# First adaLN modulation computed in two column halves, first-norm squares summed per token tile, constants loaded in parts

## The chip, the cores and the metric

The kernel runs on one core of one Trainium2 chip. The metric is the device time of one execution in microseconds (us). Before the change the median of 3 runs is 1749.76 us (1749.06 to 1752.15). A difference of about 0.2%, 3.5 us, is what a timing of this kernel can tell from none.

## The reference, cut to what matters

A two-layer diffusion backbone over 512 latent tokens and 128 context tokens, width 1024, all in float32. `x` is split in two streams, latents (conditioned by `c`) and context (conditioned by `c_ctx`), which share all weights.

```
def rmsnorm(x, g):
    y = x * lax.rsqrt(jnp.mean(x * x, axis=-1, keepdims=True) + EPS)
    return y * g

def layer(x, cond, lp, ...):                       # twice
    mod = silu(cond) @ lp['w_ada'] + lp['b_ada']   # (1024) @ (1024, 6144)
    sh1, sc1, g1, sh2, sc2, g2 = jnp.split(mod, 6)
    h = rmsnorm(x, lp['norm1']) * (1 + sc1) + sh1  # the first norm
    proj = h @ lp['w_in']
    ...                                            # conv, three attentions
    x = x + g1 * (y @ lp['w_out'])
    h = rmsnorm(x, lp['norm2']) * (1 + sc2) + sh2  # the second norm
    u = conv3(h @ lp['w_up'], lp['conv_ff'])
    x = x + g2 * ((silu(ua) * ub) @ lp['w_down'])
```

The outputs are the final RMSNorm of both streams and the context stream's keys and values.

## The kernel before, in words

Every engine has its own instruction list, written out by hand, and the lists meet at counting semaphores (`wait_ge`, `then_inc`). An engine runs its list strictly in order, so a waiting instruction holds all behind it. SyncE (SP) issues all DMAs, also in one list.

`X` holds the tokens transposed: 128 partitions by 8 feature tiles (`t` or `k`, 0 to 7) by 644 columns (512 latents, 128 context tokens, 4 of padding). The tokens come in as five token tiles of 128 (`XIN`); TensorE (PE) transposes them into PSUM, eight transposes a tile, and VectorE (DVE) copies them to `X`.

The first norm of a layer goes like this. ScalarE (ACT) squares each feature tile of `X` into `SQ`; DVE adds them up in `SUM` (all but the last); PE multiplies `SUM`, and then the last `SQ`, as the stationary operand by a column of ones, five matmuls each, one column wide (`first_sums`, `last_sums`); DVE turns the sums to means, GpSimd (POOL) raises them to -0.5 (`norm_root`), and PE spreads the roots over the partitions (`spread_roots`, five matmuls). DVE multiplies `X` by them (`normalise`, giving `XN`).

The shift and the scale of the first norm are columns 0 to 2047 of `mod`. They take 16 "items" (`x`), each a 512 KB block of `w_ada` of 128 rows by 1024 columns, staged in `AS0` (layer 0; ten slots, so that items from 10 on wait for a slot) or in `BS_D`, `BS_H`, `BS_N` (layer 1). PE multiplies the condition (`CT`, 32 columns) with each item in four matmuls of 256 columns (`ada_products`). Items 0 to 7 give the shift, 8 to 15 the scale. ACT copies each result to `R` (`first_move`), PE transposes it (`ada_rows`), DVE adds the bias (`modulation`, into `MOD`), and when both are there makes the gain `AB` (`gains`), which releases `mod_ok`.

Then, per feature tile `t`, ACT writes `HF` = `XN` * `AB` + `MOD` and rounds it to `H_hi` (`modulate`), DVE writes the rest `H_lo` (`norm_rest`). This split lets PE do float32 products as three rounded ones. Weights are split alike: ACT writes `W_hi` (`item`), POOL `W_lo` (`low`). The first projection chunk has four weight items, `s` = 0 to 3, each for two feature tiles `k`: 2 x 5 token tiles x 3 products = 30 matmuls of 512 columns. On ACT, `W_hi` of item 0 stands ahead of the eight `modulate` steps, of item 1 behind the second, and of items 2 and 3 behind the eighth. A weight item can be used by PE once POOL has written its `W_lo`.

The second norm has the same steps, with the squares made as the output projection finishes; there ACT writes `W_hi` of the third up-projection item behind `modulate` of `t` = 4.

The feature tiles are independent: tile `t` of `HF` needs only columns `128 t` to `128 t + 127` of the shift and of the scale.

Of the kernel before, what the change touches and what calls it, by code (L numbers as in the profile page):

```python
# [313 lines left out]
def backbone_program(nc, x_prompt, x_sample, cache_mla_ckv, cache_mla_kpe, cache_gqa_k, cache_gqa_v,  # L314
# [5 lines left out]
    with ctx:  # L320
# [57 lines left out]
        b = ExitStack()  # L378
        GC = sb("GC", [P, 2, T], F32, b)
# [59 lines left out]
        const_in, c_in, f_in, mask_ok = sem("const_in"), sem("c_in"), sem("f_in"), sem("mask_ok")  # L439
# [39 lines left out]
        def staged(l, x):  # L479

            if l == 0:
                return AS0[:, x % NAS, :], as_in[x % NAS], 16 * (x // NAS + 1)
            return (BS_D[:, x, :] if x < 2 else BS_H[:, x - 2, :] if x < 12 else BS_N[:, x - 12, :]), bs_in[x], 16
# [187 lines left out]
        def _(sp):  # L671
            sp.dma_start(K[:, :], consts).then_inc(const_in, 16)
# [3 lines left out]
            sp.dma_start(CR[0:8, :], c.rearrange("a (k p) -> (a k) p", p=P)).then_inc(c_in, 16)  # L676
            sp.dma_start(CR[8:16, :], c_ctx.rearrange("(k p) -> k p", p=P)).then_inc(c_in, 16)
# [27 lines left out]
            def stage_ada(l, x):  # L705
# [4 lines left out]
                sp.dma_start(rows, ada_src(l, x)).then_inc(landed_, 16)  # L710

            for l in range(DEPTH):
# [36 lines left out]
                if l == 0:  # L749
                    vectors()  # L750
                    for x in range(8 * ADA_A):
                        stage_ada(0, x)
                for r in range(NATTADA + NPROJ + NOUT):
# [27 lines left out]
                    if l and r == RAW - 1:  # L781
                        vectors()
                    if r == RAW:
# [42 lines left out]
                if l + 1 < DEPTH:  # L826

                    for x in range(NBS):
                        if x == 2:
                            sp.wait_ge(w_used, l * NW + (SPL + NW - 4))  # L830
                        if x == 12:
                            sp.wait_ge(x_pre, (l + 1) * KT)
# [14 lines left out]
        def _(pool):  # L847
# [6 lines left out]
            pool.wait_ge(const_in, 16)  # L854
# [14 lines left out]
            for l in range(DEPTH):  # L869
# [6 lines left out]
                for s in range(10, NPROJ):  # L876
                    item(l, s)
                rope_queries(nc.gpsimd, pool, l, 1)
# [23 lines left out]
        def _(act):  # L902
            def copy(dst, src):
# [6 lines left out]
                                 ACT.Silu).then_inc(c_silu, 1)  # L910

# [9 lines left out]
            def square(N, t):  # L921
                if t >= 2:
                    act.wait_ge(ss_add, N * 6 + max(t - 2, 1))
# [22 lines left out]
            def first_move(l, sc):  # L946

                act.wait_ge(aw_used, l * (8 * ADA_A) + 8 * sc + 8)
                if sc:
                    act.wait_ge(ada_tr, l * 3 + sc)  # L950
                copy(R[:, :], PS[:, sc, 0:256]).then_inc(ada_ev, 1)

            for l in range(DEPTH):
                act.wait_ge(x_fin, l * KT + 1)
                for t in range(4):
                    act.wait_ge(x_fin, l * KT + (t + 1))
# [1207 lines left out]
```

## Time and profile before

| | |
|---|---|
| median of 3 runs | 1749.76 us |
| the profiled execution's own time | 1751.95 us |
| its span, first to last instruction | 1749.9 us |
| mean granted TensorE clock | 0.984 of full |
| PE busy | 1676.6 us, 96% of the span |
| DVE, ACT, POOL busy | 57%, 34%, 31% |
| chain of work that ended last | PE 85%, ACT 6%, DVE 4%, issue 2%, POOL 1%, DMA 1% |

The chain of work is read backwards from the last instruction, at each step to what released it. PE holds 85% of it, so nearly all of the span is PE working through its list, and the rest stands at a few places where PE waits for the other engines: the start, the first norm of each layer, and the second norm of each layer.

### The profile page before, as it was taken

Reading aid. Unit: us, or ns where it says so; the run is one execution under the profiler, and the core shown is the slowest. Engines: PE = TensorE matmul, PEld = TensorE weight load, DVE = VectorE, ACT = ScalarE, POOL = GpSimd, SP = SyncE. Lnnn points to the kernel's source line nnn. Section 1 sums busy time; section 2 is a strip of 40 time slices with the busy share of each in tenths; the row PEclk is TensorE's granted clock in tenths of the full one; section 3 lists DMA queues with packets and bytes.
Section 4 is the critical chain, followed back from the end, with each engine's and each line's share of the span. In section 5 each row is a group of like instructions: output and inputs, shape, how many; then the busy total and the mean of one; then the engine's idle time right before and its main releaser. Section 6 shows DMA issues by size and latency. Waiting matters only on the chain.

```text
span 1749.9 us, 29736 instructions
## 1 busy us (share of the span) xinstructions
PE 1676.6 (96%) x11742; PEld 1515.1 (87%) x11742; DVE 995.9 (57%) x1604; ACT 596.0 (34%) x1101; POOL 543.3 (31%) x297
## 2 busy tenths in 40 slices
PE   6999988999999999999989999899999999999998
PEld 4888555798999999999968965568899999999997
DVE  4365455336766666666842844541476666666675
ACT  3423444425322222222352234453342222222224
POOL 0454010222433333344324510112233333333332
PEclk8999999999999999999989999999999999999999
DMA  8322520241222222222712335004112222222221
GB/s 315 105 84 69 183 83 1 69 137 49 73 77 80 72 72 72 72 72 73 267 48 85 97 124 151 24 13 157 49 61 73 79 77 72 72 72 76 80 73 61
DMA packets 148448, 156.16 MB, mean 89 GB/s; under 512 B 8280, under 2 KB 118404, under 8 KB 148356
## 3 DMA queue, kind: packets, MB, share of 16 engines
q1 hardware_dynamic: 148356, 154.87, 28.1%
q8 instruction: 66, 1.08, 0.2%
q14 instruction: 26, 0.21, 0.0%
HBM read 151.54 MB, written 3.31 MB: 88 GB/s over the span
## 4 chain that ended last, share of the span: by engine, by line
PE 85%; ACT 6%; DVE 4%; issue 2%; POOL 1%; DMA 1%; SPq 1%; ACTq 0%; DVEq 0%
PE PS L1165 80%; PE PS L1169 4%; ACT HF L932 2%; ACT PT L904 1%; POOL SS L874 1%; DMA AS<-in_w_ada_dram 1%; ACT PR L1038 1%; ACT H_hi L904 1%; POOL W_lo L858 1%; ACT W_hi L904 0%; DVE CF L2002 0%; DVE X L1763 0%; DVE CF L2005 0%; DVE H_lo L1737 0%; DVE HO L1948 0%
## 5 line engine op out<-in xcount | busy, mean ns | idle before, releaser
L858 POOL TENSOR_TENSOR W_lo<-RW,W_hi 128x1024 fp32r<-128x1024 f32 (+1 forms) x184 | 482.8, 2633 | 923.8 <-ACT W_hi L904 923.8
L1165 PE MATMUL PS<-H_hi,W_hi 128*128 128x384 f32 x1856 | 577.7, 311 | 9.7 <-DVE H_lo L1737 5.4
L1165 PE MATMUL PS<-H_hi,W_lo 128*128 128x384 f32 x1856 | 577.7, 311 | 0.0
L1165 PE MATMUL PS<-H_lo,W_hi 128*128 128x384 f32 x1856 | 577.4, 311 | 0.0
L1165 PEld LDWEIGHTS PS<-H_hi,W_hi 128*128 128x128 f32 x1856 | 353.0, 190 | 12.1 <-issue 10.1
L1165 PEld LDWEIGHTS PS<-H_hi,W_lo 128*128 128x128 f32 x1856 | 351.5, 189 | 0.0
L1165 PEld LDWEIGHTS PS<-H_lo,W_hi 128*128 128x128 f32 x1856 | 351.4, 189 | 0.1
L904 ACT ACTIVATE W_hi<-RW 128x1024 fp32r<-128x1024 f32 (+1 forms) x184 | 191.3, 1047 | 105.0 <-PE PS L1165 105.0
L1165 PE MATMUL PS<-G_hi,W_hi 128*128 128x384 f32 x704 | 218.7, 311 | 2.2 <-DVE G_lo L2015 2.2
L1165 PE MATMUL PS<-G_lo,W_hi 128*128 128x384 f32 x704 | 218.1, 310 | 0.0
L1165 PE MATMUL PS<-G_hi,W_lo 128*128 128x384 f32 x704 | 217.9, 310 | 0.0
L904 ACT ACTIVATE U<-PS 128x384 f32<-128x384 f32 (+1 forms) x176 | 67.3, 435 | 385.5 <-PE PS L1165 385.1
L2005 DVE SCALAR_TENSOR_TENSOR CF<-U,VT,CF 128x644 f32<-128x644 f32 x88 | 191.1, 2171 | 10.2 <-DVE CF L2002 2.4
L2000 DVE TENSOR_SCALAR CF<-U,VT 128x644 f32<-128x644 f32 x88 | 52.9, 601 | 240.2 <-ACT U L904 239.8
L2002 DVE SCALAR_TENSOR_TENSOR CF<-U,VT,CF 128x644 f32<-128x644 f32 x88 | 134.1, 1524 | 10.9 <-DVE CF L2000 3.7
L2028 DVE TENSOR_TENSOR DN<-PS,DN 128x384 f32<-128x384 f32 (+1 forms) x288 | 121.0, 480 | 26.1 <-PE PS L1165 26.1
L1165 PEld LDWEIGHTS PS<-G_hi,W_hi 128*128 128x128 f32 x704 | 132.9, 189 | 2.6 <-DVE G_lo L2015 2.6
L1165 PEld LDWEIGHTS PS<-G_hi,W_lo 128*128 128x128 f32 x704 | 133.7, 190 | 0.0
L1165 PEld LDWEIGHTS PS<-G_lo,W_hi 128*128 128x128 f32 x704 | 132.6, 188 | 0.0
L904 ACT ACTIVATE G_hi<-CF 128x644 fp32r<-128x644 f32 x44 | 32.7, 744 | 237.5 <-DVE CF L2011 237.5
L1165 PE MATMUL PS<-W_hi,H_hi 128*128 128x512 f32 (+1 forms) x240 | 91.4, 381 | 8.8 <-DVE H_lo L1737 7.4
L904 ACT ACTIVATE PT<-PS 128x512 f32<-128x512 f32 (+1 forms) x102 | 53.8, 577 | 112.1 <-PE PS L1169 107.9
(195 smaller groups left out, 1891.0 us busy)
## 6 DMA issues: line engine op xcount, KB each, us to landing
RW<-in_w_up_dram SPq DMA_DIRECT2D x88, 512.0 KB, 3.7
RW<-in_w_ada_dram SPq DMA_DIRECT2D x48, 512.0 KB, 4.0
RW<-in_w_down_dram SPq DMA_DIRECT2D x44, 512.0 KB, 3.6
RW<-in_w_in_dram SPq DMA_DIRECT2D x28, 512.0 KB, 3.7
AS<-in_w_ada_dram SPq DMA_DIRECT2D x16, 512.0 KB, 11.6
GS<-in_w_ada_dram SPq DMA_DIRECT2D x14, 512.0 KB, 6.9
BS_H<-in_w_ada_dram SPq DMA_DIRECT2D x10, 512.0 KB, 10.0
RW<-in_w_out_dram SPq DMA_DIRECT2D x32, 128.0 KB, 2.8
```

The lines of the kernel that those rows point to most:

```text
L858: nc.gpsimd.tensor_tensor(W_lo[:, slot, 0:width], RW[:, raw, 0:width], W_hi[:, slot, 0:width].bitcast(F32), ALU.subtract).then_inc(w_lo, 1)
L874: nc.gpsimd.tensor_tensor(SS[:, 1, 0:40], SS[:, 0, 0:40], K[:, K_MH:K_MH + 40], ALU.pow).then_inc(hp, 1)
L904: return nc.scalar.activation(dst, src, ACT.Copy)
L932: nc.scalar.activation(HF[:, t % 2, c0:c1], XN[:, t % 2, c0:c1], ACT.Identity, bias=MOD[:, 24 * w + t, cond:cond + 1], scale=AB[:, w, t, c ...
L1038: nc.scalar.activation(prob_ap(step, u), score_ap(step, u), ACT.Exp, bias=stat(step, 0, u), scale=scale, accum_out=stat(step, 1, u)).then_ ...
L1165: return nc.tensor.matmul(out, lhsT, rhs, start=start, stop=stop, skip_group_check=True)
L1169: return nc.tensor.transpose(out, in_, K[0:n, K_ID:K_ID + n])
L2000: v.tensor_scalar(CF[:, ch, s, :], U[:, ch, s, 0:T], column(0), None, ALU.mult).then_inc(cv_own, 1)
L2002: v.scalar_tensor_tensor(CF[:, ch, s, :], U[:, ch, s, 1:T + 1], column(1), CF[:, ch, s, :], ALU.mult, ALU.add).then_inc(cv_own, 1)
L2005: v.scalar_tensor_tensor(CF[:, ch, s, :], U[:, ch, s, 2:T + 2], column(2), CF[:, ch, s, :], ALU.mult, ALU.add).then_inc(cv_done, 1)
L2028: ins = v.tensor_tensor(out, src, out, ALU.add)
```

## The change

In words, part by part:

1. The 16 items are cut another way. An item is now 256 rows by 512 columns, still 512 KB, with `h` = x // 8 the column half, `sc` = x // 4 % 2 shift or scale, and x % 4 the block of rows. Items 0 to 7 give shift and scale of feature tiles 0 to 3, items 8 to 15 those of tiles 4 to 7. Each takes eight matmuls of 128 columns (`first_products`) in place of four of 256.
2. DVE makes `MOD` and `AB` per half (`first_modulation`), the second half in the midst of `norm_rest`, ahead of `t` = 4. ACT copies `R` of the second half and waits for `mod_ok` again ahead of `modulate` of `t` = 4.
3. PE has items 8 to 15 in layer 0 behind the 30 matmuls of weight item 0, in layer 1 ahead of them. In both layers the transposes of the second half stand behind weight item 0.
4. In layer 0, ACT squares a whole token tile at a time (`SQ_X`, 128 x 1024), and PE sums it with eight one-column matmuls that accumulate in one column (`token_sums`), between the transposes of the token tiles. DVE's adds into `SUM` go away there. Layer 1 and the second norms keep the old way.
5. In layer 1, PE does items 0 to 3 ahead of the sums and 4 to 7 behind them, and `spread_roots` behind item 7.
6. The constants are loaded in five parts: the identity first, the ones and the -0.5s behind the first token tile, masks and rotary tables behind the 16 items. The condition vectors are loaded ahead of the tokens, and PE waits for their SiLU ahead of the first transpose. SP has items 8 to 15 of layer 0 behind the first three weight loads. DVE arranges the masks behind the first norm.
7. `normalise` of `t` = 1 stands behind the first half's modulation.
8. In the second norm of each layer, ACT writes `W_hi` of the third up-projection item behind the square of `t` = 6, no longer behind `modulate` of `t` = 4.

The diff, cut to what the text speaks of:

```
@@ sync (SP)
-            sp.dma_start(K[:, :], consts).then_inc(const_in, 16)
+            constant(K_ID, K_ID + P, const_in)
+            sp.dma_start(CR[0:8, :], c.rearrange("a (k p) -> (a k) p", p=P)).then_inc(c_in, 16)
+            sp.dma_start(CR[8:16, :], c_ctx.rearrange("(k p) -> k p", p=P)).then_inc(c_in, 16)
             for i in range(TT):
                 src = x_sample[0, P * i:P * (i + 1), :] if i < QT else x_prompt[0, :, :]
                 sp.dma_start(XIN[:, i, :], src).then_inc(x_in[i], 16)
+                if i == 0:
+                    constant(K_ONE, K_ONE + P, ones_in)
+                    constant(K_MH, K_N, ones_in)
...
-                    for x in range(8 * ADA_A):
+                    for x in range(8):
                         stage_ada(0, x)
...
+                    elif r == RAW - 1:
+                        for x in range(8, 16):
+                            stage_ada(0, x)
+                        constant(K_MASK, K_ONE, rest_in)
+                        constant(K_SEL, K_MH, rest_in)
@@ scalar (ACT)
+            for i in range(TT):
+                ...
+                nc.scalar.activation(SQ_X[:, i % 2, :, :], X[:, :, TILE0[i]:TILE0[i] + P], ACT.Square).then_inc(sq_x, 1)
...
                 first_move(l, 0)
-                first_move(l, 1)
                 item(l, 0)
-                act.wait_ge(mod_ok, l * 2 + 1)
                 for t in range(KT):
+                    if t == 4:
+                        first_move(l, 1)
+                    if t % 4 == 0:
+                        act.wait_ge(mod_ok, l * 3 + 1 + t // 4)
                     modulate(l * 2, 0, t)
                     if t == 1:
                         item(l, 1)
...
                     if t == KT - 2:
                         item(l, NPROJ + NOUT + 1)
+                        item(l, NPROJ + NOUT + 2)
                 for t in range(KT):
                     modulate(l * 2 + 1, 1, t)
-                    if t == 4:
-                        item(l, NPROJ + NOUT + 2)
@@ tensor (PE)
+            pe.wait_ge(c_in, 32)
+            tr(PS[:, 6, 0:16], CR[:, :]).then_inc(c_tr, 1)
+
+            def token_sums(i):
+                pe.wait_ge(sq_x, i + 1)
+                pe.wait_ge(ones_in, 32)
+                for t in range(KT):
+                    ins = mm(PS[:, 6, 256 + i:257 + i], SQ_X[:, i % 2, t, :], ONES[:, 0:1], t == 0, t == KT - 1)
+                ...
+            pe.wait_ge(c_silu, 1)
             for i in range(TT):
...
+                if i:
+                    token_sums(i - 1)
+            token_sums(QT)
...
+            def first_products(l, x):
+                rows, landed_, value = staged(l, x)
+                pe.wait_ge(landed_, value)
+                h, sc, kp = x // 8, x // 4 % 2, x % 4
+                for kk in range(2):
+                    for g in range(4):
+                        ins = mm(PS[32 * g:32 * g + 32, 7 * h, P * sc:P * (sc + 1)], CT[:, 2 * kp + kk, :],
+                                 rows[:, 512 * kk + P * g:512 * kk + P * (g + 1)],
+                                 kp == 0 and kk == 0, kp == 3 and kk == 1)
+                ins.then_inc(aw_used, 1)
...
-                for x in range(8 * ADA_A):
+                for x in range(8):
+                    first_products(l, x)
+                    if l and x == 1:
                         pe.wait_ge(x_fin, l * KT + 6)
                         vector_rows()
+                    if l and x == 3:
                         first_sums(l * 2)
                         last_sums(l * 2)
+                spread_roots(l * 2)
+                ada_rows(l * 6, PS[:, 2, :]).then_inc(ada_tr, 1)
+                def late_products():
+                    for x in range(8, 16):
+                        first_products(l, x)
+                if l:
+                    late_products()
...
                     ins.then_inc(w_used, 1)
+                    if s == 0:
+                        if l == 0:
+                            late_products()
+                        pe.wait_ge(ada_ev, l * 6 + 2)
+                        rows_of(PS[:, 7, 256:512], R).then_inc(ada_tr, 1)
```

PE's list at the start of layer 0 (K is the constants, for transposes the identity and for sums the ones; NS the roots; R a row of `mod`). Before:

```order
L1169 MATMUL PS<-K,XIN 128x128 x40
L1169 MATMUL PS<-K,CR 128x16
L1169 MATMUL PS<-K,FR 128x8
...
L1165 MATMUL PS<-AS,CT 32x256 x36
L1165 MATMUL PS<-K,SUM 128x1 x5
L1165 MATMUL PS<-K,SQ 128x1 x5
L1165 MATMUL PS<-AS,CT 32x256 x12
L1165 MATMUL PS<-K,NS 128x128 x5
L1165 MATMUL PS<-AS,CT 32x256 x4
L1169 MATMUL PS<-K,R 128x128 x2
L1165 MATMUL PS<-AS,CT 32x256 x12
```

PE's list at the same place, now:

```order
L1196 MATMUL PS<-K,CR 128x16
L1196 MATMUL PS<-K,XIN 128x128 x16
L1192 MATMUL PS<-K,SQ_X 128x1 x8
L1196 MATMUL PS<-K,XIN 128x128 x8
...
L1192 MATMUL PS<-K,SQ_X 128x1 x16
L1196 MATMUL PS<-K,FR 128x8
...
L1192 MATMUL PS<-AS,CT 32x128 x64
L1192 MATMUL PS<-K,NS 128x128 x5
L1196 MATMUL PS<-K,R 128x128 x2
L1192 MATMUL PS<-W_hi,H_hi 128x512
```

At the first "..." the rows of eight sums and eight transposes repeat for the third and fourth token tile. The ten one-column sums, which stood between the items, are now 40 and stand among the transposes; of the items only half (64 matmuls of 128 columns) stand ahead of the first product, and the other 64 with the second pair of R's transposes follow 30 products later.

ACT's list in the first norm, from `modulate` of `t` = 3 on. Before:

```order
L932 ACTIVATE HF<-XN,MOD,AB 128x512
L932 ACTIVATE HF<-XN,MOD,AB 128x128
L904 ACTIVATE H_hi<-HF 128x644
L932 ACTIVATE HF<-XN,MOD,AB 128x512
L932 ACTIVATE HF<-XN,MOD,AB 128x128
L904 ACTIVATE H_hi<-HF 128x644
```

ACT's list there, now:

```order
L962 ACTIVATE HF<-XN,MOD,AB 128x512
L962 ACTIVATE HF<-XN,MOD,AB 128x128
L925 ACTIVATE H_hi<-HF 128x644
L925 ACTIVATE R<-PS 128x256
L962 ACTIVATE HF<-XN,MOD,AB 128x512
L962 ACTIVATE HF<-XN,MOD,AB 128x128
L925 ACTIVATE H_hi<-HF 128x644
```

The copy of the second half's R, which waits for item 15, now stands between `t` = 3 and `t` = 4, and `modulate` of `t` = 4 to 7 and `W_hi` of weight items 2 and 3 are queued behind it.

ACT's list in the second norm, around the last squares. Before:

```order
L924 ACTIVATE SQ<-X 128x644 x3
L904 ACTIVATE W_hi<-RW 128x1024
L924 ACTIVATE SQ<-X 128x644
L932 ACTIVATE HF<-XN,MOD,AB 128x512
L932 ACTIVATE HF<-XN,MOD,AB 128x128
L904 ACTIVATE H_hi<-HF 128x644
```

ACT's list there, now:

```order
L954 ACTIVATE SQ<-X 128x644 x3
L925 ACTIVATE W_hi<-RW 128x1024 x2
L954 ACTIVATE SQ<-X 128x644
L962 ACTIVATE HF<-XN,MOD,AB 128x512
L962 ACTIVATE HF<-XN,MOD,AB 128x128
L925 ACTIVATE H_hi<-HF 128x644
```

The second `W_hi` there is the one that stood behind `modulate` of `t` = 4.

## Rows read from the trace of the kernel before

**Rows 1.** Chain that ended last, first norm of layer 0: start us, us, what.

```profile
11.62 12.88 DMA AS<-in_w_ada_dram
...
39.10 1.21 ACT HF L932 x2
...
47.86 1.22 ACT HF L932 x2
...
55.36 1.05 ACT W_hi L904
...
58.93 31.64 PE PS L1165 x168
```

**Rows 2.** PE in order of time, 5 to 46 us: start us, us, operation.

```profile
13.59 0.23 PE L1169 MATMUL PS<-K,CR 16*128 16x16 f32 x1
...
15.44 0.28 PE L1169 MATMUL PS<-K,VR 70*128 70x70 f32 x1 [1.56 <-ACT CT L909]
...
25.55 2.29 PE L1165 MATMUL PS<-K,SUM 128*128 128x1 f32 x10
...
29.91 2.79 PE L1165 MATMUL PS<-AS,CT 128*32 128x256 f32 x24
...
38.20 0.44 PE L1169 MATMUL PS<-K,R 128*128 128x128 f32 x2 [0.50 <-ACT R L904]
42.35 0.76 PE L1165 MATMUL PS<-W_hi,H_hi 128*128 128x512 f32 x1 [3.71 <-DVE H_lo L1737]
```

**Rows 3.** DVE's copies of transposed tokens, 9 to 12 us.

```profile
9.54 0.69 DVE L1674 COPY X<-PS 128x512 f32<-128x512 f32 x1 [0.16 <-PE PS L1169]
10.39 0.69 DVE L1674 COPY X<-PS 128x512 f32<-128x512 f32 x1 [0.16 <-PE PS L1169]
```

**Rows 4.** Stretches: us, busy PE (x) PEld, DVE, ACT, POOL, PE clock, DMA.

```profile
9.00:11.00 2.00, 2.00 (x11) 2.00 (x10) 1.68 (x3) 0.00 (x0) 0.00 (x0) 1.00 1.01 401
12.00:13.60 1.60, 1.60 (x17) 1.43 (x15) 1.60 (x3) 0.00 (x0) 0.00 (x0) 1.00 1.02 330
...
25.00:30.00 5.00, 5.00 (x32) 4.43 (x28) 0.17 (x1) 0.00 (x0) 0.00 (x0) 0.50 1.03 410
...
42.40:45.60 3.20, 3.20 (x8) 2.52 (x9) 2.19 (x5) 3.17 (x5) 1.64 (x1) 0.50 0.67 175
45.80:48.00 2.20, 2.20 (x11) 1.75 (x11) 2.20 (x4) 1.92 (x4) 0.54 (x1) 1.00 0.10 24
```

**Rows 5.** The page's DMA issues: line, count, KB each, median us to landing.

```profile
RW<-in_w_out_dram SPq DMA_DIRECT2D x32, 128.0 KB, 2.8
```

**Rows 6.** PE in order of time, first norm of layer 1.

```profile
878.06 1.07 PE L1165 MATMUL PS<-BS_D,CT 128*32 128x256 f32 x16
...
880.09 1.28 PE L1165 MATMUL PS<-K,SUM 128*128 128x1 f32 x10 [0.96 <-DVE SUM L1706]
...
885.44 1.38 PE L1165 MATMUL PS<-K,NS 128*128 128x128 f32 x10
```

**Rows 7.** Stretches of the first norm of layer 1.

```profile
880.00:882.00 2.00, 1.91 (x17) 1.91 (x18) 0.23 (x4) 0.07 (x1) 0.00 (x0) 1.00 0.00 0
882.00:885.00 3.00, 3.00 (x29) 1.69 (x28) 0.17 (x1) 0.00 (x0) 1.17 (x1) 0.50 0.00 0
...
897.50:902.40 4.90, 4.79 (x11) 3.80 (x12) 3.71 (x7) 4.84 (x8) 2.38 (x1) 0.50 0.46 123
```

**Rows 8.** Chain that ended last, first norm of layer 1.

```profile
894.36 1.21 ACT HF L932 x2
...
914.20 31.60 PE PS L1165 x168
```

**Rows 9.** Chain that ended last, second norm of layer 1.

```profile
1268.93 1.05 ACT W_hi L904
...
1271.87 1.27 DVE H_lo L1737
...
1273.18 5.70 PE PS L1165 x36
```

More of the change, by code:

```diff
@@ L378, in backbone_program @@
         b = ExitStack()
+        SQ_X = sb("SQ_X", [P, 2, KT, P], F32, b)
+        b.close()
+        b = ExitStack()
         GC = sb("GC", [P, 2, T], F32, b)
@@ L826, in _ @@
                 if l + 1 < DEPTH:
[L828 to L832, printed above, removed]
+                    for x in (10, 11):
+                        stage_ada(l + 1, x)
+                    sp.wait_ge(w_used, l * NW + (SPL + NW - 4))
+                    for x in range(10):
+                        stage_ada(l + 1, x)
+                    sp.wait_ge(x_pre, (l + 1) * KT)
+                    for x in range(12, NBS):
                         stage_ada(l + 1, x)
@@ L910, in _ @@
                                  ACT.Silu).then_inc(c_silu, 1)
+            for i in range(TT):
+                if i < QT:
+                    act.wait_ge(x_ev, 2 * i + 2)
+                else:
+                    act.wait_ge(x_fin, KT)
+                if i >= 2:
+                    act.wait_ge(sq_x_used, i - 1)
+                nc.scalar.activation(SQ_X[:, i % 2, :, :], X[:, :, TILE0[i]:TILE0[i] + P], ACT.Square).then_inc(sq_x, 1)
+            act.wait_ge(ones_in, 32)
             def split_hi(slot, raw, value, used, width):
@@ L944, in ada_move, with first_move @@
                 copy(R[:, :], PS[:, 7, 0:256]).then_inc(ada_ev, 1)
[L946 to L951, printed above, removed]
-            for l in range(DEPTH):
-                act.wait_ge(x_fin, l * KT + 1)
-                for t in range(4):
-                    act.wait_ge(x_fin, l * KT + (t + 1))
-                    square(l * 2, t)
-                for t in range(4, KT):
+            def first_move(l, h):
+                act.wait_ge(aw_used, l * (8 * ADA_A) + 8 * h + 8)
+                if h:
+                    act.wait_ge(ada_tr, l * 3 + h)
+                copy(R[:, :], PS[:, 7 * h, 0:256]).then_inc(ada_ev, 1)
+            for l in range(DEPTH):
+                for t in range(KT if l else 0):
                     act.wait_ge(x_fin, l * KT + (t + 1))
@@ L1172, in _ @@
             pe.wait_ge(const_in, 16)
+            pe.wait_ge(c_in, 32)
[5 more added lines that the diff above has]
+                    ins = mm(PS[:, 6, 256 + i:257 + i], SQ_X[:, i % 2, t, :], ONES[:, 0:1], t == 0, t == KT - 1)
+                if i < TT - 1:
+                    ins.then_inc(sq_x_used, 1)
+                else:
+                    ins.then_inc(st_mm, 2)
+            pe.wait_ge(c_silu, 1)
             for i in range(TT):
@@ L1721, in norm_start @@
                 roots(N)
-                for t in range(2):
-                    normalise(N, t)
+                normalise(N, 0)
             def normalise(N, t):
@@ L1732, in normalise, with norm_rest @@
                                 ALU.mult).then_inc(xn, 1)
-            def norm_rest(N):
+            def norm_rest(N, middle=None):
+                normalise(N, 1)
                 for t in range(KT):
+                    if t == 4 and middle:
+                        middle()
                     dve.wait_ge(h_hi, N * KT + (t + 1))
@@ L1778, in _ @@
                 own = Chain(dve, dve_own, l * DVE_OWN)
-                if l == 0:
-                    for t in range(1, KT - 1):
-                        add_square(0, t)
                 norm_start(l * 2)
                 dve.wait_ge(v_ev, l + 1)
-                for sc in range(ADA_A):
-                    dve.wait_ge(ada_tr, l * 3 + sc + 1)
-                    modulation(sc, PS[:, 2 + 2 * sc, 0:256]).then_inc(mod_raw, 1)
-                gains(l, 0)
-                norm_rest(l * 2)
+                first_modulation(l, 0)
+                norm_rest(l * 2, lambda: first_modulation(l, 1))
+                if l == 0:
+                    arrange_masks()
                 dve.wait_ge(pj_ev, l * NPJ + 5)
```

89 lines of the change are left out of this document (47 added, 42 removed).

## The prediction

> **What bounds the kernel now.** I read the shares by engine first: PE is busy for 96% of the span and holds 85% of the chain that ended last, so a change pays only where PE waits or runs at half clock. Then the chain through the first norms, PE's instructions in order of time there, and the stretches with their granted clock.
>
> In layer 0, PE works through the items as they land; item 8 lands at 24.5 us [rows 1], and from 25.55 on PE is behind its own list: ten one-column sums, items, spread roots, R's transposes. ACT's first `HF` is at 39.10 [rows 1], the first product at 42.35 [rows 2]. From there two lists run side by side: PE does weight items 0 and 1 (60 products), ACT does eight `modulate` steps and then `W_hi` of weight item 2 at 55.36, POOL its `W_lo`, and PE starts that item at 58.93 [rows 1]. From then on PE runs without a break, so the start of weight item 2 is the mark by which I measure: what moves it moves the end. ACT's side needs 58.93 - 39.10 = 19.83 us from the first `HF` to the mark, and 58.93 - 47.86 = 11.07 us from `HF` of `t` = 4. In layer 1 it is the same: 894.36 to 914.20, 19.84 us [rows 8]. So before, both sides meet at the mark with little to spare.
>
> In the second norm, ACT's `W_hi` between `t` = 4 and `t` = 5 delays `H_lo` of `t` = 5, for which PE waits until 1273.18 [rows 9].
>
> **What the clock does.** Between 9 and 11 us the column of the granted clock says 1.00 [rows 4], but four transposes take 10.39 - 9.54 = 0.85 us [rows 3], 0.213 each, and at 12 us some 17 start in 1.6 us [rows 4], half of that. So the first transposes ran at 1.2 GHz, whatever that column says, and the rise came after some 4 us in which PE did nothing else. From 25 to 30 us PE is busy all the time, mostly with one-column sums, and the granted clock stays at 0.50 [rows 4]. In layer 1 the sums ran at 1.00 between 880 and 882, and then the clock fell to 0.50 [rows 7].
>
> The Trainium skill ("TensorE: Matmul & The Clock Gate", Part 1, What's actually happening) states the same for a start: the throttled clock is the default, and activity releases it. By that rule the trace agrees, the paces above being 2 to 1; by the printed 1.00 alone, a sum would cost 0.11 us at the start and not 0.218, which is the first rival below.
>
> **Part by part, layer 0.**
>
> *Start.* PE waits for the identity, the conditions and their SiLU ahead of the first transpose. The third DMA is issued at some 1.6 us by the pace of SP's list; small transfers land 2.8 us after issue [rows 5], so 4.4; from the transposed conditions to PE's next instruction it took 15.44 - 13.59 = 1.85 [rows 2]. First transpose at 6.3, taken between 5.5 and 7.
>
> *Sums.* 40 one-column matmuls in place of 10. Ten of these showed as 20 records (10 for SUM, 10 for SQ) in 29.91 - 25.55 = 4.36 us, 0.218 each at half clock [rows 2]. Now 80 records: 17.4 us. The 40 transposes at 0.213 are 8.5. Since each group of eight transposes is followed by 3.5 us of sums, I let the clock stay at half throughout. With 0.2 of waiting for the first square this ends at 6.3 + 17.4 + 8.5 + 0.2 = 32.4. Bounds: all at full clock, half of it, 13 us; with one stretch at full clock after the first 16 transposes, some 3.5 less than 25.9. The DMAs don't hide this: item 7 landed one item ahead of 24.5, about 23.2, and now some 1.8 us earlier (the 0.72 MB of constants held back, at the 401 to 410 GB/s of [rows 4]), so that PE comes to it late by more than 10 us.
>
> *Then* FR, the wait for its copy and four small transposes, 1.3: 33.7. Eight items: 0.93 each at half clock [rows 2], 1.07 / 2 = 0.53 at full [rows 6]; the same columns in twice as many matmuls, for which I add nothing (at most 0.4 each). Dense work again, so three at half and five at full clock: 5.4, to 39.1. Spread roots 1.4 at full [rows 6]: 40.5. To ACT's first `HF` 1.5 (0.9 from R's transposes to `HF` before [rows 1, 2], 0.6 because DVE's first `normalise` now stands in front): 42.0. First product 3.25 later, as before: 45.3, against 42.35.
>
> *The second half.* PE does 30 products; after an idle stretch of some 4 us the clock was half for the first eight [rows 4], 3.4 us, then 22 at 0.235 (11 rows in 2.2 us at 1.00, the first of them begun before [rows 4]), 8.6 in all: 53.9. Then items 8 to 15, 8 x 0.53 = 4.3: 58.2. They have landed: SP's list waits at item 10 until PE has done item 0, near 34.6, and six items at 1.3 us each are in by some 46; if not, each us late is a us lost. ACT's copy of R (0.5) and the same 0.9 as above: `HF` of `t` = 4 at 59.6. Behind that wait ACT has four `modulate` steps and `W_hi` of item 2, POOL its `W_lo`: 11.07 us. The mark falls at 70.7, 11.7 later than before. The gain of needing only eight items is paid back here, because ACT's last four steps now start after PE's first weight item plus eight items, and not in its shadow.
>
> *Half clock again.* PE finishes weight item 1 at about 59.1 + 7.1 = 66.2 and is idle for 4.5 us. After idle stretches of this kind PE ran at 0.50 for 3.2 us at 42.4 [rows 4] and for 4.9 at 897.5 [rows 7], half of which is lost: 1.6 to 2.5, I take 2.0. Layer 0: +13.7.
>
> **Layer 1.** Items 0 to 3 take 2.1 from 878.06 [rows 6], the vectors' transposes 0.6: the sums start at 880.8 instead of 880.09, take 2.3 at full clock, items 4 to 7 another 2.1 (POOL's root is hidden beneath), spread roots 1.4: 886.6. `HF` at 888.1, 6.3 earlier than 894.36. PE's items 8 to 15 end at 891.3, as `H_lo` comes; 30 products at 0.235 without a break, so at full clock, to 898.4; then 0.9 and 11.07: the mark at 910.4, 3.8 earlier than 914.20. Of the 6.3 us, 2.5 are lost to waiting for the second half. PE is idle for 4.9 us ahead of the mark, and starts it at half clock: 2.0 back. Layer 1: -1.8. Bounds: if the clock falls behind the sums as before [rows 7], some 3 us of it go; if the restart is cheap, -3.5.
>
> **Second norms.** ACT's `W_hi` (1.05) goes from between `t` = 4 and 5 to between the last two squares, where ACT waits for DVE's residual anyway; POOL's `W_lo` no longer runs beside DVE's `H_lo` of `t` = 5, which took 1.27. `H_lo` of `t` = 5 comes 1.05 to 1.5 earlier, and PE's last three tiles follow at ACT's pace, as close as before. I take 1.4 in each layer, -2.8; at least 0, where the moved `W_hi` delays the last square.
>
> **At nothing.** DVE's removed adds and its mask copies (beside PE's products), ACT's squares, POOL's later wait for the tables (long landed): cover is PE's list in each case.
>
> **Sum.** 13.7 - 1.8 - 2.8 = +9.1. The profiled execution took 1751.95 (span 1749.9 and 2.05 around it), so it would take 1761.0; it lay 2.2 above the median of 1749.76, which becomes 1758.9.
>
> **Rivals.**
> 1. *PE's clock is full at the start.* If the sums and transposes among the tokens go at 0.11 each, they take 13 us and end at 19.6; then item 7 at 21.5 sets the pace, the first product comes at 28.2, the second half's `HF` at 42.4, the mark at 53.5, 5.4 earlier. Total -5.4 + 2.0 - 1.8 - 2.8 = -8.0: 1741.8. This is the case on the other side, and it decides at the end of the sums: below about 23 us the change is not slower. For it speaks the printed 1.00, against it the pace of the transposes and the sums at 0.50. 10%.
> 2. *PE stays at half clock into weight item 0.* The eight items and the products behind them then go at 1.2 GHz: items +2.0, spread +1.4, 30 products at 0.43 +4.3, late items +3.2: +20, 1770. For it: before, the clock stayed at half through the whole stretch of sums and items from 25 to 30 us; against it: eight dense products at 0.50 were followed by 1.00 at 45.8 [rows 4]. 12%.
> 3. *The clock rises on the first 16 transposes and again soon,* so that about half of the sums go at full clock, and the restarts are cheap: +0 to +4, near 1752. 12%.
>
> **How the numbers follow.** My forecast, with its own range of 1753 to 1765 (the first product of layer 0 some 3.5 us earlier or later, layer 1 between -3.5 and +0.5, the second norms between -2.8 and 0), has 66%; the rivals have 10, 12 and 12%. What can be told from no change is 0.2%, 3.5 us. Slower by more: most of the forecast, rival 2, a little of rival 3: 0.76; within it 0.12; faster 0.12. The range of 8 in 10 is 1750 to 1767, which leaves out rival 1 and the better half of rival 2.
>
> **What would show it.** In PE's time line of layer 0, 80 records of SQ_X at about 0.22 us each, ending near 32 us; first product near 45; ACT's second copy of R near 58 and a wait of `HF` for it; a wait of PE of 4 to 5 us for `W_lo` at weight item 2, with a granted clock of 0.50 behind it; the mark near 70.7 in layer 0 and near 910.4 plus the shift of layer 0 in layer 1. In the second norms no `W_hi` stands between `HF` of `t` = 4 and 5, and PE starts the last three tiles some 1.4 us sooner after the first `HF`. It would be wrong if the sums show at 0.11, or if PE finds `W_lo` of item 2 ready.

## The result and the profile after

The changed kernel takes 1764.97 us (median of 4 runs, 1764.53 to 1765.58), beside it the kernel before 1749.41. The ratio on record is 1.0078, 95% interval 1.0066 to 1.0090; the two medians, of four runs each, lie 15.6 us apart, which is 0.89% and the upper end of that interval. Against all 24 runs of before that stood beside the first experiments (median 1749.76) it is 15.2 us. Forecast were 1758.9, 9.1 us slower, with a range of 1750 to 1767. The direction and the mechanism came out; the size was 6 us short, and 3.7 of these hang on a place that the prediction never looked at.

The profiled execution after took 1764.53 (span 1762.7, granted clock 0.987), 12.6 more than the profiled one before. That one lay 2.2 above its median, this one 0.4 below: this is the rest of the 15.2.

First the chain of waits in layer 0 of the changed kernel (start us, us, what), which answers to [rows 1].

```profile
42.52 1.21 ACT HF L962 x2
...
45.50 13.05 PE PS L1192 x158
...
59.90 1.21 ACT HF L962 x2
...
67.39 1.05 ACT W_hi L925
...
68.51 2.36 POOL W_lo L878
...
70.91 29.22 PE PS L1192 x144
```

The first `HF` comes at 42.52 instead of 39.10, `HF` of `t` = 4 at 59.90 instead of 47.86, the mark at 70.91 instead of 58.93. From `HF` of `t` = 4 to the mark it is 11.01 us, 11.07 before: the same steps, started later.

PE in order of time in layer 0 (start us, us, operation, in brackets the wait), against [rows 2]:

```profile
8.47 1.97 PE L1196 MATMUL PS<-K,XIN 128*128 128x128 f32 x8 [1.21 <-DMA XIN<-in_x_sample_dram]
10.23 3.41 PE L1192 MATMUL PS<-K,SQ_X 128*128 128x1 f32 x16
...
25.27 6.83 PE L1192 MATMUL PS<-K,SQ_X 128*128 128x1 f32 x32
...
33.45 5.20 PE L1192 MATMUL PS<-AS,CT 128*32 128x128 f32 x128
38.57 1.38 PE L1192 MATMUL PS<-K,NS 128*128 128x128 f32 x10
...
45.50 0.76 PE L1192 MATMUL PS<-W_hi,H_hi 128*128 128x512 f32 x1 [5.33 <-DVE H_lo L1808]
...
54.80 3.70 PE L1192 MATMUL PS<-AS,CT 128*32 128x128 f32 x128
...
70.91 0.80 PE L1192 MATMUL PS<-W_hi,H_hi 128*128 128x512 f32 x1 [4.48 <-POOL W_lo L878]
```

The sums stand in groups of 16 records at 3.41 us, 0.213 each, and end at 32.0; from 8.47 on PE works without a gap. Then stretches of PE (us, length, busy, granted clock, DMA):

```profile
10.20:13.40 3.20, 3.20 (x18) 1.00 1.00 313
...
46.00:50.00 4.00, 4.00 (x11) 0.50 0.72 263
50.00:52.00 2.00, 2.00 (x10) 0.94 0.52 125
72.00:74.00 2.00, 2.00 (x6) 0.50 0.93 281
74.00:76.00 2.00, 2.00 (x10) 0.97 0.72 148
```

In the first stretch the column says 1.00, and yet the sums take 0.213 us each, as they did with 0.50 in the column before (0.218). The trace's first record of the clock is a rise to full at 36.6 us; ahead of it there is none, and the column shows 1.00 all the same. There the column does not tell the pace; the duration of a known operation does. Behind each idle stretch (45.50, 70.91) PE runs at half clock.

The chain in layer 1's first norm, against [rows 8]:

```profile
892.14 8.15 PE PS L1192 x126
...
901.72 1.21 ACT HF L962 x2
...
912.58 1.21 ACT HF L962 x2
...
921.19 2.35 POOL W_lo L878
...
923.58 6.46 PE PS L1192 x20
```

How much later the same instruction starts in after than in before, place by place, shows where a change gains and loses time. This difference is called the offset below:

| place (start of) | before | after | later by | forecast |
|---|---|---|---|---|
| mark, layer 0 | 58.93 | 70.91 | 11.98 | 11.7 |
| first square sums of the projections (HS), layer 0 | 73.88 | 87.36 | 13.48 | 13.7 |
| first SUM of the second norm, layer 0 | 370.42 | 382.79 | 12.37 | 13.7 |
| first XN, second norm of layer 0 | 402.87 | 416.59 | 13.72 | 13.7 |
| memset of DN behind that norm | 421.12 | 433.52 | 12.40 | 12.3 |
| first HF, layer 1 | 894.36 | 901.72 | 7.36 | 6.0 |
| mark, layer 1 | 914.20 | 923.58 | 9.38 | 8.5 |
| HS, layer 1 | 929.11 | 940.08 | 10.97 | 10.5 |
| memset of DN behind layer 1's second norm | 1276.88 | 1286.21 | 9.33 | 9.1 |
| first OUT, at the end | 1739.81 | 1752.82 | 13.01 | 9.1 |

Up to 1286 us the forecast is followed to within 1.4 us at every place. Between there and the end 3.7 us are lost, in a piece of code that the diff doesn't touch: the first pairs of layer 1's up-projection. VectorE there in the changed kernel, and below it GpSimd:

```profile
1332.54 0.56 DVE L2075 TENSOR_SCALAR CF<-U,VT 128x644 f32<-128x644 f32 x1 [1.93 <-ACT U L925]
1333.24 2.91 DVE L2077 SCALAR_TENSOR_TENSOR CF<-U,VT,CF 128x644 f32<-128x644 f32 x1
1336.30 2.79 DVE L2080 SCALAR_TENSOR_TENSOR CF<-U,VT,CF 128x644 f32<-128x644 f32 x1
1339.01 3.26 DVE L2103 TENSOR_TENSOR DN<-PS,DN 128x384 f32<-128x384 f32 x8
```

```profile
1333.06 5.33 POOL L878 TENSOR_TENSOR W_lo<-RW,W_hi 128x1024 fp32r<-128x1024 f32 x2 [4.91 <-ACT W_hi L925]
```

The convolution's second step (1333.24) starts 0.18 us behind GpSimd's `W_lo` (1333.06) and takes 2.91 us, where it takes 0.89 alone. So the adds into DN come late (1339.01), PE waits 1.9 us for them, and its clock falls:

```profile
1338.00:1340.00 2.00, 0.09 (x2) 1.00 0.41 123
1340.00:1342.00 2.00, 2.00 (x9) 0.61 0.83 244
1342.00:1344.00 2.00, 2.00 (x10) 0.53 0.00 0
```

1.9 us of waiting and 0.39 x 2 + 0.47 x 2 = 1.7 at the lower clock make 3.6.

### The profile page after: what moved, and what is told of

The parts are those of the page before. It is cut to its first block, busy times and chain, and to the rows that moved or that the text cites. A ratio compares the mean times of both kernels' runs of the same rounds, so it can differ in the third digit from the quotient of the medians.

```text
span 1762.7 us, 30360 instructions
## 1 busy us (share of the span) xinstructions
PE 1688.9 (96%) x12058; PEld 1537.6 (87%) x12058; DVE 995.9 (56%) x1599; ACT 595.5 (34%) x1098; POOL 542.7 (31%) x297
## 4 chain that ended last, share of the span: by engine, by line
PE 63%; issue 20%; POOL 9%; ACT 4%; DVE 3%; DMA 0%; POOLq 0%; SPq 0%; DVEq 0%; ACTq 0%
PE PS L1192 58%; POOL W_lo L878 8%; PE PS L1196 5%; ACT PT L925 1%; ACT HF L962 1%; POOL SS L894 1%; ACT PR L1066 1%; ACT H_hi L925 0%; DMA XIN<-in_x_sample_dram 0%; ACT PMM L925 0%; DVE HO L2022 0%; DVE CF L2077 0%; DVE X L1841 0%; DVE HS L1873 0%; ACT HO L925 0%
```

## The experiments

The times of before differ a little from one set to the next (medians 1749.76, 1749.31 and 1750.21); each ratio is to the runs beside it.

**Sums by ScalarE.** The 80 one-column sums go off PE: ScalarE squares the token tile as it landed and accumulates its rows in the same instruction.

```
-    nc.scalar.activation(SQ_X[:, i % 2, :, :], X[:, :, TILE0[i]:TILE0[i] + P], ACT.Square)
+    nc.scalar.activation(SQ_X[:, i % 2, :, :]..., XIN[:, i, :], ACT.Square, accum_out=NS[:, 0, i:i + 1])
-    token_sums(i - 1)        # PE
```

> The changed kernel without TensorE's 80 one-column sums: ScalarE squares each token tile as it landed (XIN, tokens on the partitions) and accumulates the row sums in the same instruction. Theory (the 80 sums at half clock, 80 x 0.21 = 17 us among the transposes, are what makes layer 0 late): PE's transposes end near 15 us, item 7 lands near 21.5 and sets the pace, then 6.9 us as now from the end of the items to the first product: 28.4 instead of 45.50. The mark (start of weight item 2 in layer 0) moves from 70.91 to about 54, and the time from 1764.97 to about 1748. Rival (the loss of layer 0 is in the second half's wait ahead of weight item 2, not at the start): the mark stays behind 66 us, and the time at 1760 or more. Second rival (the late items do not land in time once the first half is early): first product near 28, but PE waits for items 10 to 15 after weight item 0, mark near 60.

Measured: 1751.3 us (10 runs, 1750.41 to 1753.96), ratio to before 1.0016 (1.0006 to 1.0025): 13.7 less than the changed kernel. PE in order of time:

```profile
8.04 5.81 PE L1194 MATMUL PS<-K,XIN 128*128 128x128 f32 x32 [0.70 <-DMA XIN<-in_x_sample_dram]
...
24.45 1.08 PE L1190 MATMUL PS<-AS,CT 128*32 128x128 f32 x16 [0.32 <-DMA AS<-in_w_ada_dram]
...
32.39 0.77 PE L1190 MATMUL PS<-W_hi,H_hi 128*128 128x512 f32 x1 [3.99 <-DVE H_lo L1804]
```

The transposes end at 13.8, item 7 lands at 24.4 (not 21.5), and the first product comes at 32.39, 13.1 earlier; the mark moves from 70.91 to 57.39. The first product and the mark come 4.0 and 3.4 us later than said, mostly because item 7 lands 2.9 later. The theory holds: the sums were the loss of layer 0's start, and with them gone PE waits up to 0.7 us for each item, so the DMA sets the pace. The rivals fall: the mark lies well ahead of 66, and PE waits for none of items 8 to 15. The transposes show the clock too: 32 of them with no sums between take 5.81 us, 0.18 each; in the changed kernel eight take 10.23 - 8.47 = 1.76, 0.22 each.

**The old sums in layer 0**, ten on PE behind item 7, VectorE adding the squares again; halves and loads as changed.

```
-                    if l and x == 3:
+                    if x == (3 if l else 7):
                         first_sums(l * 2)
```

> The changed kernel with the first norm's sums in layer 0 as they were before (ScalarE squares feature tiles, VectorE adds them, PE does ten one-column sums, here behind item 7); the halves and all else stay. Theory: ten sums at half clock take 4.4 us once, behind item 7 at some 21.5 us; roots and spread 2; first product near 32, mark near 57.5, time near 1751. Rival (the clock, not the number of sums, is what counts: without them PE is idle between transposes and items and runs at half clock into weight item 0): first product near 36, mark near 66, time near 1760.

Measured: 1754.12 us (1752.74 to 1757.32), ratio 1.0024 (1.0014 to 1.0034). The first product comes at 38.35, later than the theory (32) and its rival (36) had it; the mark, at 64.08, and the time lie between the two:

```profile
25.55 2.30 PE L1184 MATMUL PS<-K,SUM 128*128 128x1 f32 x10
27.71 2.27 PE L1184 MATMUL PS<-K,SQ 128*128 128x1 f32 x10
31.63 2.50 PE L1184 MATMUL PS<-K,NS 128*128 128x128 f32 x10 [1.65 <-POOL NS L886]
```

Twenty records of sums at half clock take 4.4 us as said. But between 18 and 23 us PE, waiting for items, worked 1.9 us of 5, and from 23.2 to 43.7 us its granted clock was 0.50, so the spread roots take 2.50 instead of 1.38. Both theory and rival have a part in it. And this kernel does not lose the 3.7 us in layer 1: its offset is the same before and behind the up-projection's first pairs (2.60 and 2.60).

**W_hi of weight item 2 early**, in both layers:

```
                     modulate(l * 2, 0, t)
                     if t == 1:
                         item(l, 1)
+                    if t == 3:
+                        item(l, 2)
```

> The changed kernel with one ScalarE step moved in both layers: W_hi of weight item 2 behind the fourth modulate step, where ScalarE waits for the second half anyway, instead of behind the eighth. Theory (at the mark PE waits for ScalarE's chain of four modulate steps, W_hi, W_lo, 11 us long, which now starts after weight item 0): W_lo of item 2 is ready near 53.5, PE runs on from weight item 1 without a wait, mark of layer 0 at 66.0 instead of 70.91, no half clock behind it (1.5 us); in layer 1 the same 4.5 to 5 us and 1.6 us. In all -11 to -13, near 1753. Rival (H_lo of t = 4 and 5 comes as late as W_lo): mark of layer 0 not before 69, in all -4 or less.

Measured: 1751.3 us (1747.56 to 1754.97), ratio 1.0008 (0.9998 to 1.0018), 13.7 less than the changed kernel, the forecast being 11 to 13. GpSimd, and then the chain:

```profile
52.76 2.40 POOL L878 TENSOR_TENSOR W_lo<-RW,W_hi 128x1024 fp32r<-128x1024 f32 x1 [2.30 <-ACT W_hi L925]
```

```profile
60.11 38.33 PE PS L1194 x198
```

`W_lo` is ready at 55, and PE runs 198 matmuls from weight item 1 on without a break. One moved line is worth as much as taking out the sums, without touching them. That the two gains are equal is chance: this one stands in both layers, 5.6 us at the HS of layer 0 (offset 7.92 for 13.48) and 6.8 at that of layer 1, counted from the layer's start. What was late at the mark was not the second half itself but a weight split that stood behind it on ScalarE.

**Late items first** in layer 0, as in layer 1:

```
-                if l:
-                    late_products()
+                late_products()
```

> The changed kernel with items 8 to 15 of layer 0 ahead of weight item 0, as layer 1 has them; the transposes of the second half stay behind weight item 0. Theory: items 10 to 15 land between 38 and 47 us, so PE ends them near 47.5 and starts the first product at 48 instead of 45.50; in exchange PE is not idle for 5 us ahead of it; weight item 0 ends near 55.5, the second half's HF comes at 56.5 instead of 59.90, and the mark near 67.5 instead of 70.91: -3, near 1762. Rival (the wait for the items costs more than it brings): mark at 71 or later, no change or slower.

Measured: 1761.35 us (1757.3 to 1763.72), ratio 1.0069 (1.0048 to 1.0089), 3.6 less than the changed kernel; `HF` of `t` = 4 at 54.85, mark at 65.85. In the chain:

```profile
38.57 7.75 DMA AS<-in_w_ada_dram
...
46.37 3.85 PE PS L1192 x29
```

PE waits for the items until 46.4, one us less than said, and the mark gains 5 instead of 3. The place of the late items is somewhat over a third of layer 0's loss (5.1 of 13.5 us at HS).

**Without part 8**, and **part 8 alone** on the kernel before:

```
                         item(l, NPROJ + NOUT + 1)
-                        item(l, NPROJ + NOUT + 2)
                 for t in range(KT):
                     modulate(l * 2 + 1, 1, t)
+                    if t == 4:
+                        item(l, NPROJ + NOUT + 2)
```

> The changed kernel without part 8: in the second norms ScalarE's W_hi of the third up-projection item is back behind modulate of t = 4. The trace of the changed kernel shows the second norm 1.3 us shorter in each layer, and in layer 1's first up-projection pair 3.7 us longer: there VectorE's convolution step starts 0.2 us behind GpSimd's W_lo instead of 0.2 us ahead of it, takes 2.9 us instead of 0.9, and PE waits and falls to half clock. Theory (part 8 only gives its 2.6; the 3.7 hang on which of two engines comes first by some tenths of a us, whatever shifted them): both second norms lose 1.3, time near 1767.5, the 3.7 there or not. Rival (part 8 itself, by GpSimd's earlier W_lo, brings the 3.7): they are gone, time near 1764.

> The kernel before with part 8 alone. Theory: 1.3 us less in each second norm, 2.6 in all, near 1747.2. Rival (part 8 brings the 3.7 us in layer 1's first up-projection pair): 1751 and the longer VectorE step in that place. Second rival (the second norm's gain is taken back at once, PE waits for the next thing): no change, 1749.8.

Measured: without it 1767.31 us (1767.06 to 1769.43), 2.3 more than the changed kernel; alone 1748.58 (1746.51 to 1750.49), ratio 0.9997 (0.9987 to 1.0006), 0.7 less than before: neither the 2.6 nor the first rival's 1751, and not to be told from the second rival's no change. Without part 8 the first pairs of layer 1's up-projection still lose 2.2 us, and with part 8 alone they lose nothing: the first rival falls. Why part 8 brings less alone is in the granted clock of its second norm in layer 0, here and below it in before:

```profile
404.00:406.00 2.00, 0.87 (x6) 1.00 0.72 215
406.00:408.00 2.00, 2.00 (x11) 0.57 0.00 0
408.00:410.00 2.00, 2.00 (x10) 0.58 0.03 8
```

```profile
408.00:410.00 2.00, 2.00 (x9) 0.50 0.00 0
```

In before the half clock lay there too, but hidden behind ScalarE's chain to `H_lo` of `t` = 5, which came only at 417.4; with that chain shorter it counts: of 1.3 us won, 0.86 are given back (offsets -1.65, -2.97, then -2.11). In layer 1 part 8 alone does the same (-3.72, -5.03, then -4.18), but there before had its half clock earlier, at the sums (0.52; columns as in [rows 4]):

```profile
1254.00:1256.00 2.00, 2.00 (x19) 1.09 (x22) 0.17 (x1) 0.00 (x0) 1.18 (x1) 0.52 0.30 87
```

So its trace gains another 1.35 us on before ahead of that norm's `XN` (from -2.37 to -3.72), which is not part 8's. In the changed kernel the second norm of layer 0 loses its clock earlier, in the gate items and sums, where it costs 1.35 (the step from 12.37 to 13.72 in the table), and keeps a full clock in the up-projection:

```profile
412.00:414.00 2.00, 2.00 (x23) 0.51 0.17 51
414.00:416.00 2.00, 2.00 (x19) 0.64 0.03 8
```

**W_hi of weight item 0 ahead of the copy of R:**

```
-                first_move(l, 0)
                 item(l, 0)
+                first_move(l, 0)
```

> The changed kernel with one ScalarE step moved in both layers: W_hi of weight item 0 ahead of the copy of R instead of behind it, so that GpSimd's W_lo of item 0 is written before VectorE makes the gain AB. Theory (AB takes 1.50 us instead of 0.17 because it begins while GpSimd's W_lo runs, and the first HF waits for it): AB takes about 0.2, the first HF and all that hangs on it come 1.3 us earlier in both layers, the mark of layer 0 at 69.6, time 2.6 us lower, near 1762.4. Rival (AB is slow for its own form): it stays at 1.5, no change.

Measured: 1761.33 us (1759.29 to 1762.83), ratio 1.0063 (1.0047 to 1.008), 3.6 less. VectorE's AB in this kernel takes 0.17 us, so the rival falls; below it GpSimd's `W_lo`:

```profile
41.26 0.17 DVE L1824 SCALAR_TENSOR_TENSOR AB<-MOD,VT 128x8 f32<-128x8 f32 x1
```

```profile
34.56 2.36 POOL L878 TENSOR_TENSOR W_lo<-RW,W_hi 128x1024 fp32r<-128x1024 f32 x1 [1.17 <-ACT W_hi L925]
```

In the changed kernel it was 1.50, and it ended just behind GpSimd's `W_lo`:

```profile
40.99 1.50 DVE L1824 SCALAR_TENSOR_TENSOR AB<-MOD,VT 128x8 f32<-128x8 f32 x1
```

```profile
40.13 2.34 POOL L878 TENSOR_TENSOR W_lo<-RW,W_hi 128x1024 fp32r<-128x1024 f32 x1 [6.20 <-ACT W_hi L925]
```

40.13 + 2.34 = 42.47, and 40.99 + 1.50 = 42.49: VectorE's small step ends when GpSimd's large one does. The Trainium skill ("SBUF — State Buffer", SBUF: two separate sides) says that VectorE with two inputs from SBUF and GpSimd take turns at a shared pair of ports, and that whichever starts first holds it for its whole instruction. By that rule the traces agree, here and at 1333 us, where the first of the two `W_lo` takes 2.41 us, to 1335.47, and VectorE's step ends at 1336.15. The mark of layer 0 came at 69.28, 1.63 earlier; layer 1 gained 0.2 of its 1.3 only (AB there had been 0.38). Another 1.5 of the 3.6 come from elsewhere: the up-projection loses 2.2 us here and not 3.7.

**The place in VectorE's list.** Counting VectorE's entries in the order of execution, each of the 13 traces of this case has a pause of some 0.36 us ahead of entry 1793 (the first is 0; entries are all that the trace records, waits and register steps too). In before it is a step whose delay does no harm; the change took ten entries out of the list ahead of it (the adds of the squares above all), so that the pause fell on the TENSOR_SCALAR at 1332.54 above, which waited 1.93 us where it waits 1.58 otherwise. That let GpSimd go first. All seven kernels with 2497 entries (the changed one, sums by ScalarE, W_hi early, late items, without part 8, W_hi of item 0, and the three edits together, below) lose 2.2 or 3.7 us there: 2.2 in the two where PE's clock stayed full behind the wait (without part 8, W_hi of item 0), 3.7 where it fell. The ones with 2507 or 2509 (before, part 8 alone, old sums) lose nothing. Ten empty entries test it:

```
+                if N == 0:
+                    for spare in range(10):
+                        v.memset(HF[:, 0, spare:spare + 1], 0.0)
```

> The changed kernel with ten VectorE memsets of one column each added ahead of layer 0's first root, where VectorE waits for 7 us; nothing else differs. In every trace so far VectorE pauses 0.36 us at the same place of its list, counted from the start: its entry 1793, in layer 1's first up-projection pairs. The change made VectorE's list ten entries shorter, so another instruction stands there: the first step of a convolution whose second step then comes 0.2 us behind GpSimd's W_lo. Theory (the pause hangs on the place in the list, and the 3.7 us on the pause): with ten entries more the pause falls where it fell before, ahead of an earlier step, no 3.7 us; all else as in the changed kernel, 1761.3. Rival (the 3.7 hang on the times at which the two engines arrive, not on the list): they stay, 1765.

Measured: 1761.98 us (6 runs, 1757.54 to 1763.81), ratio 1.0069 (1.0055 to 1.0082), 3.0 less than the changed kernel. VectorE at the same place:

```profile
1328.94 2.75 DVE L2080 SCALAR_TENSOR_TENSOR CF<-U,VT,CF 128x644 f32<-128x644 f32 x1 [0.50 <-DVE CF L2078]
...
1335.04 0.56 DVE L2078 TENSOR_SCALAR CF<-U,VT 128x644 f32<-128x644 f32 x1 [1.58 <-ACT U L925]
1335.74 0.89 DVE L2080 SCALAR_TENSOR_TENSOR CF<-U,VT,CF 128x644 f32<-128x644 f32 x1
1336.78 2.80 DVE L2083 SCALAR_TENSOR_TENSOR CF<-U,VT,CF 128x644 f32<-128x644 f32 x1
```

```profile
1335.92 5.92 POOL L878 TENSOR_TENSOR W_lo<-RW,W_hi 128x1024 fp32r<-128x1024 f32 x2 [4.91 <-ACT W_hi L925]
```

The pause is back ahead of entry 1793, the 0.50 in the first row, as in before; the later step starts 0.18 us ahead of GpSimd and takes 0.89; PE does not wait there, and the offset to before stays at 12.18 through the whole stretch. The theory holds, and the rival falls: nothing was changed but ten small entries in VectorE's list, 1300 us earlier. Against the changed kernel's 13.0 the end is not 3.7 lower but 0.8, because this execution came to that place 2.9 us later (12.18 for 9.33), 1.8 of it from its start: the second token tile landed 1.2 us later, and the first product came at 47.34. The medians differ by 3.0.

**The three edits together**, and then with the list filled up:

```
     W_hi: item(l, 2) behind modulate of t = 3; in layer 1 item(l, 0) ahead of first_move(l, 0)
     sums: by ScalarE, as in the first experiment
     second kernel: twelve memsets as above
```

> The changed kernel with three edits together: ScalarE sums the squares of the token tiles by itself (no one-column sums on PE in layer 0), W_hi of weight item 2 behind the fourth modulate step in both layers, and W_hi of weight item 0 ahead of the copy of R in layer 1. Theory (the start and the wait at the mark are separate costs): first product of layer 0 at 32.4, no wait at the mark, weight item 2 at 53 in layer 0 instead of 57.39 with the sums by ScalarE alone; 1.5 less from the clock; in layer 1 some 6.8 and 1.3 less. Time near 1751.3 - 14 = 1737. Rival (the gains overlap: with the start early, PE waits for late items or for H_lo instead): not below 1744.

> The combined kernel (sums by ScalarE, W_hi of weight item 2 and, in layer 1, of item 0 early) with twelve such memsets of VectorE, as many as make its list as long as with the old sums, where the pause fell beside a running convolution step and cost nothing. Theory: 3.7 us less than combined alone, 1735. Rival: 1738.6.

Measured: 1738.63 us (1735.98 to 1742.19), ratio 0.9943 (0.9925 to 0.996); with the filled list 1734.93 (1732.63 to 1737.6), ratio 0.9917 (0.9903 to 0.9932). Both beat both kernels, the second by 15 us the kernel before (1750.21 beside it). In the first, PE runs through the mark in both layers (the chain):

```profile
47.87 38.33 PE PS L1195 x198
...
892.61 38.31 PE PS L1195 x198
```

The costs were nearly separate ones: 26.3 us less than the changed kernel, where the first two edits alone brought 13.7 each. And the 3.7 us are there: 1738.63 - 1734.93, and at the place itself 3.70 in the first trace and nothing in the second.

**What the halves bring.** The kernel before with the same cures but with whole modulation and the constants in one piece:

> The kernel before (whole modulation, no halves, constants in one piece) with ScalarE's sums in layer 0, W_hi of weight item 2 behind the fourth modulate step, part 8, and VectorE's list filled up in the same manner (14 memsets). It tells what the halves bring once the two costs found are gone. Theory (the halves let the first projection start 8 items earlier and fill PE's wait in layer 1): here item 15 lands near 36, the first product comes at 41 to 43, weight item 2 at 57.5 against 54.9 in the combined kernel; in layer 1 one us gained against some 8; time near 1744, 8 us more than the combined kernel with filled list. Rival (the halves themselves bring nothing, PE does the same work anyway): within 2 us of it.

Measured: 1746.32 us (11 runs, 1744.76 to 1747.48), ratio 0.998 (0.9971 to 0.9988), 11.4 more than the combined kernel with filled list. Place by place it is another story than the theory's: HS of layer 0 comes 4.30 us earlier than in before, in the combined one 4.91. So in layer 0 the halves bring next to nothing: the first product comes at 39.45 and in the combined kernel near 33, but there PE still has its late items to do. Layer 1 up to HS gains 0.1 us without them and 9.5 with them (offsets from -3.98 to -4.11, and from -7.06 to -16.60). A reading that fits: in layer 1 the items have long landed, and PE's late items fill its wait for the first `HF`. This kernel also lacks the order of part 5 in layer 1, which goes with the halves; no run takes the two apart.

## Why the prediction was right, and where it was short

Right, by its own steps. *Sums:* 80 records, 0.218 forecast and 0.213 measured, end at 32.0 for 32.4. *Then:* first product at 45.50 for 45.3. *The second half:* `HF` of `t` = 4 at 59.90 for 59.6, mark at 70.91 for 70.7. *Half clock again:* 13.48 - 11.98 = 1.5 for 2.0. *Layer 1:* the mark 3.0 earlier relative to the layer's start (12.40 to 9.38) for 3.8, and 1.4 for 1.8 behind the restart. *Second norms:* 1.3 each for 1.4. The experiments show the two causes apart: without the sums the mark of layer 0 moves by 13.5, without the wait for `W_lo` the whole kernel gains 13.7.

One error was hidden. AB took 1.50 us and not 0.17: that VectorE's small step would start beside GpSimd's `W_lo` of item 0 was not in the sum at all. That the places came out to 0.3 us is in part luck: smaller errors on the other side cancelled it. The first transpose came at 5.32 and not 6.3, though 1.2 of that went in waiting for the second token tile, the sums ended 0.4 earlier, and the late items took 3.70 us and not 4.3.

Short, for one reason above all. The step that failed is *At nothing*: "DVE's removed adds" were costed at zero, because PE's list covers them where they stood. Their time was covered; their places in VectorE's list were not. Ten entries fewer moved a pause of 0.36 us, the pause turned round who comes first at one place, and 3.7 us of PE were lost a thousand microseconds later. The filled lists show this twice (3.0 and 3.7). Two smaller ones cancelled: +1.35 in layer 0's second norm, where the 1.4 of part 8 were right as a shift of `H_lo`, but where PE's clock falls there was not in the sum; and -1.1 in layer 0's attention (offset 13.44 to 12.37). Part 8 alone, whose code up to there is that of before, passes that attention 1.2 us faster than before's trace too, and all but one of the other traces 1.0 to 2.9 us faster. It goes with the stretches of PE at half clock there: the one slower trace (no halves) has three, before's two, the fastest (sums by ScalarE) none. That points to where the clock happened to fall in each execution; no run shows the 1.1 to be the change's. The last 2.4 are how the two profiled executions lie to their medians; the text had set off 2.2 of them, as if a profile of after would lie as far above its own median.

Of the rivals, the clock was not full at the start (the sums show 0.213, not 0.11), PE did not stay at half clock into the items (128 records in 5.20 us, 5.4 forecast), and it did not rise among the sums either, the third rival: all 80 go at 0.213.

## What to carry to other kernels

Before an instruction is moved to wait for a late result, look at what is queued behind it on its engine: here a weight split that needed nothing of that result stood there, and one line moved ahead of the wait was worth 13.7 us. A sum over what lies on the partitions is cheap as the accumulator of a ScalarE pass over data that has the other layout, and dear as one-column matmuls among transposes. And where two kernels differ by a few us in code that neither changed, compare the starts of the same instructions place by place, and count entries in the lists, before looking for a reason in the change.

## What the runs showed of the hardware that was not expected

- VectorE paused 0.36 us at the same count of its executed entries, 1793, in all 13 traces, whatever instruction stood there: ahead of a convolution step that then ran 0.36 later (before, ten filled), on the one at 1332.54 (after), or beside a running step, at no cost (old sums). The Trainium skill ("Runtime: NRT & Kernel Launch", Instruction fetch mechanics) says that instructions are fetched in blocks of 256 and that crossing from one to the next is mostly hidden; 1792 is 7 x 256. That the pause is such a fetch no run here shows: loops stand between, and a pause of the same size stands at entry 574 or 575, in layer 0's up-projection (before, old sums, ten filled), which is no multiple of 256. That such a pause is not always hidden, the 3.7 us show.
- A VectorE step of 0.89 us takes 2.75 to 3.1 when it starts behind GpSimd's `W_lo`, and one of 0.17 took 1.50. Of the second and third steps of all convolutions in the 13 traces, 922 started while a `W_lo` ran, and each took 2.75 us or more; 721 started 0.07 us or more ahead of one, and each kept its 0.89. By 0.03 us or less ahead (183) they were held all the same. At 1333 us the lead was 0.18, one way or the other.
- The granted clock's column read 1.00 at the start while known operations ran at half pace (0.213 us for a transpose or a sum). In all 13 traces the first record of the clock is a rise to full, at 10 to 39 us.
